# Attention trunk: head products copied whole to a ring, joined across partitions by DMA and GpSimd; FoX mask taken by VectorE's pass

### Which function is being tuned?

```python
def blocked_attention(q, k, v, scale, logit_fn):
    ...
        s = jnp.einsum('bqhd,bkhd->bhqk', q_i, k, preferred_element_type=jnp.float32) * scale
        s = logit_fn(s, b_i)
        pr = jax.nn.softmax(s, axis=-1).astype(v.dtype)
        return jnp.einsum('bhqk,bkhd->bqhd', pr, v)
...
def forgetting_attention(q, k, v, f_logit, b_f):
    log_f = jax.nn.log_sigmoid(f_logit.astype(jnp.float32) + b_f.astype(jnp.float32))
    cum = lax.cumsum(log_f, axis=1).transpose(0, 2, 1)
    ...
        mask = kpos[None, :] <= qpos[:, None]
        return jnp.where(mask[None, None], s + cq[..., :, None] - cum[..., None, :], NEG_INF)
...
# layer 0: mixed = concat([o_a * silu(g_a), o_b * silu(g_b)]) @ ab_w_out
# layer 1: mixed = (o_c * silu(g_c)) @ fox_w_out
h = h + mixed
```

### Which lines change?

In FoX the mask's matmul is gone. A row tile `shade` (zeros, and a triangle in its last 128 columns) is added to the scores by VectorE in the same pass that takes the row extreme, and that pass writes the negated sums into `prob`; ScalarE then takes the exponential from SBUF, and the next scores wait for VectorE's pass and no longer for the exponential. In both attention stages, for all heads but the last, ScalarE copies all 128 partitions of the product into a ring of four (`both`); a DMA issued by SyncE carries the half on the other partitions across (`across`), and GpSimd adds and gates per unit. VectorE's add `take_o` stays for the last head alone. The pass of a pair to `a_hi` moves from the tile s % 16 == 9 to 11.

```diff
@@ buffers
-            far = sp.sb("far", [P, 2, NU, 2, 2 * P])
+            both = sp.sb("both", [P, 4, 2, 2 * P])
+            across = sp.sb("across", [P, 4, 2 * P])
+            far = sp.sb("far", [P, NU, 2, 2 * P])
+            shade = sp.sb("shade", [P, S]) if fox else None
@@ sync
+                    def move(uu):
+                        b = uu // NU % 2
+                        r, other = slice(64 * b, 64 * b + 64), slice(64 - 64 * b, P - 64 * b)
+                        sync.wait_ge(taken, uu + 1)
+                        wait(sync, joined, uu - 3)
+                        sync.dma_start(across[r, uu % 4, :], both[other, uu % 4, 0, :]).then_inc(moved[uu % 4], 16)
                     for hd in range(heads):
+                        if hd > 1:
+                            move(NU * (hd - 2))
                         if hd > 0:
                             wait(sync, scored, NT * (hd - 1))
                             load_qk(...)
                         if kinds[hd] == "chk":
                             load_extra(hd)
+                        if hd > 1:
+                            for u in range(1, NU):
+                                move(NU * (hd - 2) + u)
                         load_v(hd)
@@ tensor
-                            pe.wait_ge(maxed if is_chk[s - 2] else exped, s - 1)
+                            pe.wait_ge(maxed if biased[s - 2] else exped, s - 1)
...
-                            if fox and m == 0:
-                                nc.tensor.matmul(dst[:, dst.shape[1] - 1, w - P:w], ident_b[:], causal[:], start=False, stop=False)
...
-                        wait(pe, o_done, uu - 1)
+                        wait(pe, taken, uu - 1)
+                        wait(pe, last_o, uu - 1 - LAST)
@@ scalar
-                        nc.scalar.activation(far[64 * b:64 * b + 64, m % 2, uu % NU], pv[64 - 64 * b:P - 64 * b, uu % 2],
-                                             ACT.Copy).then_inc(far_done, 1)
+                        if uu >= LAST:
+                            dst, src = far[64:P, uu % NU], pv[0:64, uu % 2]
+                        else:
+                            wait(act, gi_done, uu - 3)
+                            wait(act, joined, uu - 3)
+                            dst, src = both[:, uu % 4], pv[:, uu % 2]
+                        nc.scalar.activation(dst, src, ACT.Copy).then_inc(taken, 1)
...
-                        if s % (2 * NT) == 9 and 0 <= m < NPAIR - 1:
+                        if s % (2 * NT) == 11 and 0 <= m < NPAIR - 1:
                             give(m)
@@ vector
-                        if chk:
+                        if biased[s]:
...
+                            if fox:
+                                bias = shade[:, S - n:S]
+                            else:
+                                bias = extra[:, b, BAND - n:BAND]
...
-                        if s >= 6 and s % 2 == 0:
+                        if s % 2 == 0 and (s - 6) // 2 >= LAST:
                             take_o((s - 6) // 2)
@@ gpsimd
+                    def join(uu):
...
+                        pool.wait_ge(taken, uu + 1)
+                        nc.gpsimd.tensor_tensor(gi[r, cols], gate[r, m % 2, cols], both[r, uu % 4, 1, :], ALU.mult)\
+                            .then_inc(gi_done, 1)
+                        pool.wait_ge(moved[uu % 4], 16 * (uu // 4 + 1))
+                        nc.gpsimd.tensor_tensor(o[r, m % 2, cols], both[r, uu % 4, 0, :], across[r, uu % 4, :], ALU.add)\
+                            .then_inc(joined, 1)
...
+                    for uu in range(LAST):
+                        m, n = divmod(uu, 2 * NU)
+                        join(uu)
+                        if n == 3 and m > 0:
+                            small_parts(m - 1)
+                        if n == 2 * NU - 1:
+                            gate_pair(m)
```

More of the change, by code:

```diff
@@ L112, in build @@
     ident = G.sb("ident", [P, P])
-    ident_b = G.sb("ident_b", [P, P], BF16)
-    causal = G.sb("causal", [P, P], BF16)
     gcol = G.sb("gcol", [P, 6])
@@ L636, in _ @@
                                        pattern=[[-1, P]], channel_multiplier=1).then_inc(made, 1)
[L637 to L640, removed]
                     pool.wait_ge(rows_made, 1)
@@ L963, in _ @@
                                             None, ALU.mult).then_inc(rows_made, 1)
-                    nc.vector.tensor_copy(ident_b[:], ident[:])
                     for what, n in steps:
@@ L1002, in stage_attention @@
         TILES = NT * heads
+        LAST = NU * (heads - 1)
         fox = kinds[0] == "fox"
@@ L1005, in stage_attention @@
         first_chk = kinds.index("chk") if "chk" in kinds else heads
+        biased = [kind != "mla" for kind in kinds for _ in range(NT)]
         def lowest(s):
@@ L1067, in stage_attention @@
             in_x = [sp.sem("in_x0"), sp.sem("in_x1")]
+            shaded = sp.sem("shaded")
             scored, maxed, exped = sp.sem("scored"), sp.sem("maxed"), sp.sem("exped")
@@ L1071, in stage_attention @@
             inverted, spread, pv_done = sp.sem("inverted"), sp.sem("spread"), sp.sem("pv_done")
-            far_done, gi_done, o_done = sp.sem("far_done"), sp.sem("gi_done"), sp.sem("o_done")
+            moved = [sp.sem(f"moved{n}") for n in range(4)]
+            taken, joined, gi_done, last_o = sp.sem("taken"), sp.sem("joined"), sp.sem("gi_done"), sp.sem("last_o")
             gated, out_hi, out_lo = sp.sem("gated"), sp.sem("out_hi"), sp.sem("out_lo")
@@ L1092, in load_gate @@
                     def load_gate(m):
-                        wait(sync, gi_done, m - 1)
+                        wait(sync, gi_done, 2 * NU * (m - 1))
                         sync.dma_start(gate[:, m % 2, :], g_of(m)).then_inc(in_g[m % 2], 16)
                     sync.wait_ge(tail_stored, 16 * TAIL * nth)
+                    def move(uu):
[4 more added lines that the diff above has]
+                        sync.dma_start(across[r, uu % 4, :], both[other, uu % 4, 0, :]).then_inc(moved[uu % 4], 16)
                     for hd in range(heads):
+                        if hd > 1:
+                            move(NU * (hd - 2))
                         if hd > 0:
@@ L1105, in _ @@
                             load_gate(hd // 2)
+                    for u in range(NU):
+                        move(LAST - NU + u)
                     sync.dma_start(w_raw[:, 0:KD * 256].rearrange("q (k n) -> q k n", k=KD),
@@ L1206, in exp @@
                     def exp(s):
-                        t, chk = s % NT, is_chk[s]
+                        t = s % NT
                         act.wait_ge(maxed, s + 1)
-                        if not chk:
+                        if not biased[s]:
                             wait(act, pieces_turned, piece(s - 2) if s >= 3 else 0)
                         p = in_pieces(prob[:, s % 3, :], s)
-                        src = p if chk else in_banks(scores[:, t % 2, :], s)
+                        src = p if biased[s] else in_banks(scores[:, t % 2, :], s)
                         nc.scalar.activation(p, src, ACT.Exp, bias=neg_max[:, s % 4:s % 4 + 1],
-                                             scale=-1.0 if chk else 1.0,
+                                             scale=-1.0 if biased[s] else 1.0,
                                              accum_out=total[:, s // 2 % 4, s % 2:s % 2 + 1]).then_inc(exped, 1)
@@ L1225, in evacuate, with take_pv @@
                                                  turn[:, g % 2, 0:len(js), :], ACT.Copy).then_inc(pt_hi_done, 1)
-                    def take_far(uu):
-                        b, m = uu // NU % 2, uu // (2 * NU)
+                    def take_pv(uu):
                         act.wait_ge(pv_done, uu + 1)
                         act.wait_ge(spread, uu + 1)
-                        if uu % (2 * NU) == 0:
-                            wait(act, out_lo, m - 1)
-                        nc.scalar.activation(far[64 * b:64 * b + 64, m % 2, uu % NU], pv[64 - 64 * b:P - 64 * b, uu % 2],
-                                             ACT.Copy).then_inc(far_done, 1)
+                        if uu >= LAST:
[5 more added lines that the diff above has]
+                        nc.scalar.activation(dst, src, ACT.Copy).then_inc(taken, 1)
                     def give(m):
@@ L1249, in _ @@
                         if s >= 6 and s % 2 == 0:
-                            take_far((s - 6) // 2)
+                            take_pv((s - 6) // 2)
                         if s < TILES:
@@ L1253, in _ @@
                         m = s // (2 * NT) - 1
-                        if s % (2 * NT) == 9 and 0 <= m < NPAIR - 1:
+                        if s % (2 * NT) == 11 and 0 <= m < NPAIR - 1:
                             give(m)
-                        if s % 2 == 1 and (s - 7) // 2 >= NU * (heads - 1):
+                        if s % 2 == 1 and (s - 7) // 2 >= LAST:
                             give_last((s - 7) // 2 % NU)
@@ L1267, in row_max @@
                         hd, t = divmod(s, NT)
```

(64 more changed lines are left out.)

### What does the profiler show before the change?

How to read it: one execution, slowest core, us unless ns; L and a number is a source line. 1 busy time by engine, 2 the same in 40 slices (tenths; PEclk the granted TensorE clock), 3 DMA queues, 4 the chain that set the end, 5 groups by cost and what they waited for, 6 DMA issues and landing times. The chain is left out here.

```text
span 1796.4 us, 31733 instructions
## 1 busy us (share of the span) xinstructions
PE 1706.2 (95%) x12560; PEld 1598.2 (89%) x12560; DVE 955.3 (53%) x1854; ACT 849.1 (47%) x1757; POOL 110.3 (6%) x65
## 2 busy tenths in 40 slices
PE   6999998998999989999989999999999999899998
PEld 6999997888888879999989999998788888799998
DVE  6554585306878872353454554321088888823631
ACT  5432344417889971231533333321188898712410
POOL 0000000000222210000000000000012122100000
PEclk9999999999999999999999999999999999999999
DMA  6054568626456726111224435442375655250221
GB/s 201 24 197 150 146 167 233 179 84 178 139 159 175 187 78 212 43 47 42 107 94 130 127 109 149 132 138 94 107 172 148 154 141 146 61 199 30 77 71 36
DMA packets 179651, 227.36 MB, mean 127 GB/s; under 512 B 13285, under 2 KB 148725, under 8 KB 179504
## 3 DMA queue, kind: packets, MB, share of 16 engines
q1 hardware_dynamic: 178176, 221.51, 42.9%
q0 software_dynamic: 896, 2.96, 0.6%
q10 hardware_dynamic: 432, 0.85, 0.1%
HBM read 153.42 MB, written 77.63 MB: 129 GB/s over the span
## 5 line engine op out<-in xcount | busy, mean ns | idle before, releaser
L1766 PE MATMUL g_sums<-g_area,g_a_hi 128*128 128x256 f32 (+1 forms) x3520 | 648.8, 284 | 1.8 <-PEq L106 1.8
L1766 PEld LDWEIGHTS g_sums<-g_area,g_a_hi 128*128 128x128 f32 x3520 | 547.6, 190 | 2.2 <-issue 2.2
L1766 PE MATMUL g_sums<-g_area,g_a_lo 128*128 128x256 f32 (+1 forms) x1760 | 499.1, 284 | 0.0
L1766 PEld LDWEIGHTS g_sums<-g_area,g_a_lo 128*128 128x128 f32 x1760 | 331.8, 189 | 0.0
L1131 PE MATMUL g_sums<-g_area 128*128 128x320 f32 (+20 forms) x864 | 216.8, 360 | 10.2 <-PEq L106 4.6
L705 PE MATMUL pa_acc<-g_area,g_a_hi 128*128 128x256 f32 (+2 forms) x1024 | 204.1, 296 | 3.0 <-DVE g_area L223 2.5
L223 DVE TENSOR_TENSOR g_area<-g_w_raw,g_area 128x1024 fp32r<-128x1024 f32 (+4 forms) x90 | 113.6, 1266 | 124.4 <-ACT g_area L217 124.4
L705 PEld LDWEIGHTS pa_acc<-g_area,g_a_hi 128*128 128x128 f32 x1024 | 164.0, 191 | 4.0 <-issue 3.2
L1131 PEld LDWEIGHTS g_sums<-g_area 128*128 128x128 f32 (+3 forms) x864 | 142.3, 195 | 17.2 <-ACT fox_prob L1213 5.7
L705 PE MATMUL pa_acc<-g_area,g_a_lo 128*128 128x256 f32 (+2 forms) x512 | 150.1, 293 | 0.0
L1284 DVE TENSOR_REDUCE fox_neg_max<-g_sums 128x1 f32<-128x128 f32 (+7 forms) x128 | 96.4, 753 | 55.9 <-PE g_sums L1131 53.0
(11 more groups left out here) (233 smaller groups left out, 2824.0 us busy)
## 6 DMA issues: line engine op xcount, KB each, us to landing
g_w_raw<-in_fox_w_in SPq DMA_DIRECT2D x16, 1024.0 KB, 5.9
g_area<-f_q SPq DMA_DIRECT2D x48, 256.0 KB
g_area<-f_k SPq DMA_DIRECT2D x48, 256.0 KB
g_w_raw<-in_ab_w_in SPq DMA_DIRECT2D x10, 1024.0 KB, 5.8
ab_v<-s_v SPq DMA_DIRECT2D x16, 512.0 KB, 4.3
g_area<-s_q SPq DMA_DIRECT2D x32, 256.0 KB
g_w_raw<-in_pe_gate_w SPq DMA_DIRECT2D x8, 1024.0 KB, 5.2
f_v<-m_pr SPq DMA_DIRECT2D x32, 256.0 KB, 2.3
```

Source lines behind the costliest of these rows:

```text
L1766: last = nc.tensor.matmul(dst, a[:, k, t * P:(t + 1) * P], w[:, k0 + k, 0:n], start=(k == 0 and a is m_hi and w is w_hi), stop=(k == kt - ...
```

### How fast was the old version?

| | before |
|---|---|
| time, median of 3 runs | 1799.19 us (1796.61 to 1801.04) |
| profiled execution: its time, span | 1798.17 us, 1796.4 us |
| TensorE busy over the span | 1706.2 us, 95% |
| VectorE busy | 955.3 us, 53% |
| ScalarE busy | 849.1 us, 47% |
| GpSimd busy | 110.3 us, 6% |
| granted TensorE clock, mean | 0.989 |

### What did the forecast say?

TensorE was taken to bound both attention stages, until ScalarE ends last. Terms 15 + 3 + 4 - 5 gave 17 us less, 1799 to 1782 us, 8 times in 10 between 1770 and 1798.

### Did it help?

The edit hardly moved the run time (-0.44%).

The change took the kernel from 1797.0 us (median of 5 runs, 1796.57 to 1801.04) to 1788.15 us (median of 5, 1787.07 to 1795.25). The ratio is 0.9956 with a 95% interval of 0.994 to 0.9973, so about 7.9 us less (4.9 to 10.8). The profiled execution of after is the longest of its five (1795.25 us, span 1793.5). In its record TensorE ran at half clock for 48.5 us against 40.3 before; 6.8 us of that difference lie ahead of the first attention stage. The totals of the two profiled executions are therefore not compared; stages and heads are.

What follows compares the result with a forecast made beforehand.

Steps and rivals of the forecast that it cites:

- 15 us for the mask's matmul: TensorE in FoX: dropping the mask's matmul saves 0.12 us in each of 128 tiles, 15 us.
- Less 5 us, as ScalarE would end last: FoX: ScalarE keeps its copy and, with 230 us of work, becomes the next limit; 5 us taken back.
- Waits for VectorE, 3 us in FoX and 4 in ab: Both attention stages: VectorE loses `take_o`, 26.5 us in ab, cutting waits by 3 us in FoX and 4 in ab.
- the pass to `a_hi` at tile 11: ScalarE's pass, moved by two tiles: given as a reason not to expect late gating to stall ScalarE.
- The strongest way to the other side: DMA crossing queued behind loads delays gating past tile 11; 3 us in each of 14 passes, 1824 us; not expected.
- GpSimd's load: GpSimd's work in an attention stage goes from 50 to roughly 90 us, well within the stage.

### Why the gain was half of what was forecast

Forecast were 17 us less, 1799 to 1782 us, with 1770 to 1798 as the range. Measured were 7.9 us less by the ratio, with 1788.15 us as the median. The direction and the range held; the sum did not. Where the time went:

**Main cause of the gain.** Two halves, nearly additive. The FoX mask moved from TensorE to VectorE, made alone, took 6.1 us off the kernel (4.1 to 7.9), all of it in FoX. The ring with the crossing, which takes a 0.42 us add per unit off VectorE, made alone, took off 4.0 us (2.2 to 5.8), in both stages. Their sum of 10.1 is 2 us over what the whole change brought.

**The step that failed: 15 us for the mask's matmul.** The price was taken from one tile of 896 columns (0.17 us, cut to 0.12) and applied to all 128. That tile did fall from 1.05 to 0.86 us with the whole change, but with the matmul alone left out it fell only to 0.92; with the mask's whole half of the change, which also ends the scores' wait for the exponential, it took 0.87. The five wide tiles of each head save 0.12 to 0.13 us each and the three narrow ones nothing, so TensorE's price is 0.65 us a head and 10 us in all, 5 less than forecast.

**Less 5 us, as ScalarE would end last: right in size, not in its reason.** With the matmul left out and nothing put in its place, the head shrank by 0.37 us of these 0.65 and the kernel by 5.2 us (2.5 to 7.7), about half of the 10. The rest turned into waits of TensorE: those of the transposes for the low part went from 8.0 to 10.1 us in a stretch of 210, and those of the scores for the exponential from 2.7 to 4.3. But it is not ScalarE alone that sets this limit.

**What the next limit is.** In the wide tiles at the end of a head the second piece of the transposes waits for the low part of the piece two before; that needs the high part from ScalarE, and both stand in program order behind the exponential and the row pass of newer tiles. Neither engine is it alone. Moving the copy of the product, once per unit and four times per head, from ScalarE (0.59 us) to VectorE (0.68) made the head 0.37 us longer, 16.15 against 15.78, and the kernel slower than before, 1803.5 us. Cutting that copy on ScalarE from 0.59 to 0.22 us and giving VectorE nothing made the even FoX heads only 0.07 us shorter. VectorE's add of 0.42 us per unit, when it went, had been worth 0.33 us a head, though in the kernel before TensorE never stood waiting for that add itself. So a piece of work did not cost by the busy share of its engine, as ScalarE was the fuller of the two (185 against 175 of 210 us before). That it costs by where it stands in the loop is how these runs read; no run moved one piece within the order of its own engine but for the pass to `a_hi`, below.

**Waits for VectorE, 3 us in FoX and 4 in ab.** About right inside the stages: with the ring alone the time from first to last score fell by 3.7 us in FoX and 4.1 in ab. The kernel got 4.0 of these 7.8 us (2.2 to 5.8), and the ends of the stages, below, took 2.9 back in its trace.

**What the forecast took for harmless: the pass to `a_hi` at tile 11.** This is ScalarE's pass of 128x1024 over a gated pair of heads; the forecast read its move from tile 9 of the next pair to tile 11 as a safeguard. It is in fact a cost of about 2 us in FoX. Its 1.04 us stand on ScalarE right ahead of the parts that the widest tiles wait for, and every odd FoX head is 0.31 us longer than the even one beside it, 15.95 and 15.64 us. Put back to tile 9 with all else of the change kept, all FoX heads took 15.63 us, 2.2 us less over the seven odd ones, and the kernel about 10.1 us less than before (7.4 to 12.7); that interval overlaps the change's own, so the heads show it and the totals alone do not. In the change's trace GpSimd's gating was done 4.7 us or more ahead of the pass's old place on ScalarE in FoX, so the later place bought nothing there. In the last four pairs of ab it was done only 0.1 to 1.9 us ahead of it, and there the later place does protect: with the pass at 9 ScalarE waited 1.4 us for the gating in one chunked head, which rose to 14.54 us, while its two neighbours fell from 14.1 to 13.5.

**The strongest way to the other side** was the crossing by DMA, behind the next head's loads, making that pass late and standing ScalarE: 1824 us. It did not happen. GpSimd itself waits for crossings, 99.9 us in FoX in 27 waits, up to 6.6 us, and 95.0 in ab; but in every pair ScalarE reached the pass 3.4 us or more after the gating was done, and ScalarE and TensorE show no wait for GpSimd. The ring alone, crossing included, made the kernel faster.

**GpSimd's load** was forecast at 90 us a stage; it went from 50 to about 120 in each. An add or product of 64 x 256 takes it 0.73 us. It was off the path and cost nothing, but for the end of each stage.

**The second step that failed: the ends of the stages, which the forecast put at nothing, took back about 3 us.** In the last head VectorE multiplies the gate by the inverse sums itself, and the first of these products met GpSimd's pass of 2.4 us over the small parts of the pair before. GpSimd and VectorE at the end of FoX in the change:

```profile
1550.72 2.40 POOL L1412 TENSOR_TENSOR g_a_lo<-fox_o,g_a_hi 128x1024 fp32r<-128x1024 f32 x1
...
1552.04 1.36 DVE L1339 TENSOR_TENSOR fox_gi<-fox_gate,fox_far 64x256 f32<-64x256 f32 x1
```

The product at L1339 takes 0.42 us at its median and 1.36 here. It ends 0.28 us after GpSimd's instruction does (1553.12). At the end of ab it is worse. VectorE's product there, the transposes of TensorE that wait behind it for the low part, and TensorE's clock and busy time before and after the transposes start (the columns of the stretches: length, busy time of TensorE, its weight loads, VectorE, ScalarE, GpSimd, then granted clock, DMA share and GB/s):

```profile
657.34 2.20 DVE L1339 TENSOR_TENSOR ab_gi<-ab_gate,ab_far 64x256 f32<-64x256 f32 x1
...
661.53 1.30 PE L1159 MATMUL ab_turn<-g_ident,ab_prob 128*128 128x128 f32 x5 [3.38 <-DVE ab_pt_lo L1322]
...
658.00:661.50 3.50, 0.16 (x2) 0.02 (x1) 3.44 (x7) 1.16 (x3) 1.25 (x1) 1.00 0.17 55
661.50:664.90 3.40, 3.37 (x16) 3.40 (x17) 2.50 (x7) 2.02 (x6) 0.00 (x0) 0.50 0.00 0
```

TensorE stood for 3.38 us, where its longest wait there was 1.71 us before, and then ran 3.4 us at half clock. This is not a mishap of one trace: all five kernels with the ring have a wait of 2.8 to 3.7 us there and a stretch of 3.4 us of half clock that begins within 0.7 us of its end, and the three without it have a wait of 1.7 us and no such stretch. From the last tile's first score to the last product with v, ab grew from 9.4 to 11.8 us and FoX from 12.0 to 13.0; with the ring alone they came to 11.7 and 12.7, and with the mask's half alone to 9.4 and 12.1.

**The sum again.** With 10 us for the matmul in place of 15 and 3 us lost at the ends, the forecast's own sum is 10 + 3 + 4 - 5 - 3 = 9 us less, against 7.9 measured (4.9 to 10.8).

**Open.** The two halves add to 10.1 us and the whole to 7.9, and the intervals allow that to be chance. The collision accounts for part: with the matmul in place and the pass at 11 odd and even FoX heads differ by 0.12 us only (16.19 and 16.07), without it by 0.31. Why the first head of FoX took 14.6 us in the change's trace and 13.4 before, from its first score to that of the second head, was not tried; TensorE waited 2.9 us for the next head's load there and 0.4 before, and between none and 2.7 us in the other kernels.

### What carries over to other kernels?

When a saving is on an engine that is 95% busy with two others at 88 and 83% behind it, price it in tiles of every width, and allow for only a part of it to arrive (here about half); leaving the work out with nothing in its place tells in one run how much can arrive. Between two engines that alternate in program order, ask of each piece of work what stands right behind it and who waits for that: 0.42 us less per unit on VectorE was worth 0.33 us a head, and 0.37 less per unit on ScalarE 0.07. Look at the end of a stage too, where work that was hidden all along meets the last head. An edit that moves work later as a precaution is a change of its own, to be timed alone.

### What did the runs show of the hardware?

**A VectorE instruction with both operands in SBUF stood until a GpSimd instruction was done.** The product of 64 x 256, 416 to 426 ns otherwise, took 2196 ns at the end of ab and 1359 at the end of FoX, and in the other kernels with the ring it did likewise (2064 and 1233 with the ring alone), each time beside GpSimd's 2.4 us pass and with its end 0.28 or 0.29 us after that one's. In the kernel before, with GpSimd idle then, all four of each stage took 417 to 426 ns. The row passes and low parts, which read one operand from PSUM, did not feel it: the pass over 1024 columns took 1225 ns on average before and after, with GpSimd more than twice as busy. The Trainium skill (SBUF — State Buffer, "SBUF: two separate sides") describes the port pair that VectorE and GpSimd share as an exclusive lock held for a whole instruction, which a VectorE operation with two SBUF inputs needs against a GpSimd one that reads SBUF; the traces agree, with these numbers.

**ScalarE's exponential is slower from SBUF than from PSUM**, 777 ns against 742 on average over the same 128 shapes, 1150 against 1115 at 1024 columns. The Trainium skill (VectorE: DVE Perf Modes, "The TRN2 errata", cycle table) gives ScalarE 224 fixed cycles from SBUF and 172 from PSUM. As an estimate from that page the difference is 43 ns; the trace has 35.

**A bf16 matmul of 128 columns between two long fp32r ones** costs TensorE 0.12 to 0.13 us by the distances between starts in tiles of 512 to 1024 columns, and under 0.01 us in tiles of up to 384.

**TensorE's clock fell behind a long wait.** At the end of ab it stood for 3.38 us at the full granted clock of 2.4 GHz and then ran 3.4 us at 1.2 GHz; where its longest wait there was 1.7 us, in the three kernels without the ring, the clock stayed at its upper level.
